# Reordering the start, the middle and the last tile of a gated-recurrence encoder block

**Trace summary.** One profiled execution on the slowest core, in us unless ns is written; L12 is line 12 of the kernel. 1 busy time (PEld: TensorE's weight loads), 2 busy tenths in 40 slices (PEclk: granted clock), 3 DMA queues, 4 the chain that ended last, 5 costly groups with the idle time before them and its releaser, 6 DMA issues.

```text
span 604.8 us, 10655 instructions; the slowest of 8 cores (592.5 to 604.8 us)
## 1 busy us (share of the span) xinstructions
PE 564.7 (93%) x2910; PEld 253.1 (42%) x2910; DVE 353.5 (58%) x610; ACT 348.4 (58%) x587; POOL 193.9 (32%) x192
## 2 busy tenths in 40 slices
PE   2869889999999999997999989999999999999986
PEld 0324444444444444443444434444444444444442
DVE  0377996986878566666334224544545536555567
ACT  5486778786777788887251623434443434444463
POOL 2010442343345452225232432331332332333110
PEclk9978999998999999999999979999999999999999
DMA  8987600049212776102901951135331143312423
GB/s 169 182 185 198 183 10 10 18 67 174 40 59 87 150 162 125 21 10 43 164 13 36 167 95 49 39 87 105 88 87 46 43 105 88 88 47 76 139 74 119
DMA packets 38888, 55.19 MB, mean 91 GB/s; under 512 B 27440, under 2 KB 27824, under 8 KB 37296
## 3 DMA queue, kind: packets, MB, share of 16 engines
q1 hardware_dynamic: 35088, 37.05, 22.6%
q0 software_dynamic: 3744, 17.47, 18.3%
HBM read 57.29 MB, written 8.39 MB: 109 GB/s over the span
## 4 chain that ended last, share of the span: by engine, by line
PE 76%; DVE 7%; DMA 6%; issue 5%; ACT 3%; POOL 1%; DVEq 0%; SPq 0%; POOLq 0%; ACTq 0%
PE bank L1197 50%; PE bank L1228 17%; DMA xC<-x 2%; PE bank L1218 2%; DVE cE L914 2%; DMA xT<-xT 1%; DMA ktB<-kT 1%; DMA WAq<-w_A 1%; PE bank L1273 1%; DVE hT L876 1%; PE bank L1259 1%; DVE yo L1120 1%; PE bank L1279 1%; PE bank L1245 1%; DVE Gst L973 1%
## 5 line engine op out<-in xcount | busy, mean ns | idle before, releaser
L421 POOL TENSOR_TENSOR ypT<-ta,tb 128x512 bf16<-128x512 f32 x32 | 40.5, 1265 | 104.8 <-DVE tb L1083 104.8
L1197 PE MATMUL bank<-hT,Wza 128*128 128x512 bf16 x256 | 60.9, 381 | 0.4 <-issue 0.3
L1197 PE MATMUL bank<-hT,Wzb 128*128 128x512 bf16 x256 | 61.1, 382 | 0.0
L382 POOL TENSOR_TENSOR U<-Gst,dec 128x512 bf16<-128x512 f32 (+1 forms) x30 | 25.7, 856 | 106.1 <-DVE Gst L973 91.3
L1197 PE MATMUL bank<-Wout,ypT 128*128 128x512 bf16 x256 | 59.2, 385 | 0.0
L1197 PE MATMUL bank<-Wg,x1T 128*128 128x512 bf16 x256 | 57.7, 379 | 0.0
L1080 DVE TENSOR_TENSOR ta<-ta,bank 128x512 f32<-128x512 f32 x32 | 22.0, 687 | 60.1 <-PE bank L1197 53.4
L825 ACT ACTIVATE tg<-bank 128x512 f32<-128x512 f32 x32 | 19.1, 598 | 51.8 <-PE bank L1197 51.5
L957 DVE TENSOR_TENSOR smk<-bank,maskcs 128x512 bf16<-128x512 f32 x32 | 22.0, 686 | 31.6 <-PE bank L1260 31.6
L1197 PEld LDWEIGHTS bank<-Wout,ypT 128*128 128x128 bf16 x256 | 25.1, 99 | 31.7 <-issue 4.2
L1197 PEld LDWEIGHTS bank<-hT,Wzb 128*128 128x128 bf16 x256 | 25.1, 98 | 30.6 <-issue 1.5
(11 more groups left out here) (147 smaller groups left out, 1130.5 us busy)
## 6 DMA issues: line engine op xcount, KB each, us to landing
xT<-xT SPq DMA_DIRECT2D x16, 512.0 KB, 7.6
xC<-x SPq DMA_DIRECT2D x16, 512.0 KB, 4.8
out<-yo SPq DMA_DIRECT2D x12, 512.0 KB, 3.2
stage<-w_ab SPq DMA_DIRECT2D x8, 512.0 KB, 5.8
Wza<-w_z POOLq DMA_DIRECT2D x2, 1024.0 KB, 10.8
Wzb<-w_z POOLq DMA_DIRECT2D x2, 1024.0 KB, 11.0
Wout<-w_out POOLq DMA_DIRECT2D x2, 1024.0 KB, 13.9
Wg<-w_g POOLq DMA_DIRECT2D x2, 1024.0 KB, 18.7
```

The source lines that it names most:

```text
L382: pool.tensor_tensor(out=U[G % 2][:, 0:nb, :], in0=Gst[:, 0:nb, :], in1=dec[S % 2][:, 0:nb, tt:tt + 1].to_broadcast([128, nb, 128]), op=AL ...
L421: pool.tensor_tensor(out=ypT[s % 2][:, fb, :], in0=ta[n % 2], in1=tb[n % 2], op=ALU.add).then_inc(g_yp, 1)
L1197: ins = pe.matmul(out, lhsT=l, rhs=r, start=(i == 0), stop=(i == n - 1))
```

**Timings so far.**

| what | before |
|---|---|
| time, median of 3 (lowest to highest) | 603.1 us (601.77 to 616.68) |
| the profiled execution: time, span | 606.37 us, 604.8 us |
| busy: TensorE, VectorE, ScalarE, GpSimd | 93%, 58%, 58%, 32% |
| the chain that ended last: TensorE, VectorE, DMA | 76%, 7%, 6% |
| TensorE busy 30 to 40 us, 40 to 50 us | 7.05 us, 8.30 us |
| granted TensorE clock 30 to 40 us, 40 to 50 us | 0.86, 0.67 |
| TensorE busy in the last 25 us | 18.68 us |

**Task.**

```python
h = rms_norm(x, norm_pre)                      # x: (8, 2048, 1024)
qA, fA, iA, gA, qB, kB, vB, gB, aB, zA, zB = split(h @ w_in)
forget = lb + (1 - lb) * sigmoid(fA)           # branch A: gated recurrence, 4 heads
o_a = head_rms_norm(chunked(silu(qA) * s, 1 - forget, iA, log(forget))) * silu(gA)
log_alpha = log_sigmoid(aB @ w_gla_up + b_gla) / 16      # branch B, 4 heads
o_b = head_rms_norm(chunked(qB * s, kB, vB, log_alpha)) * silu(gB)
y = sigmoid(zA) * (o_a @ w_branch_a) + sigmoid(zB) * (o_b @ w_branch_b)
x = x + rms_norm(y @ w_out, norm_post)
x = x + sigmoid(x @ w_ple_gate) * rms_norm(p @ w_ple, norm_ple)
```

**Change tried.** The head-norm sum of the tile before (`o_sums(G0 - 1)`) moves behind the first product of a unit; two of the logarithms that free its bank move in ScalarE's order. In the first row tile, GpSimd's addition to x's rows and ScalarE's cast move behind the unit, and the sum of tile 31 moves behind two products. The second slice's squares, logarithm and reciprocal root move ahead of ScalarE's gates, with other banks for the products. The 0/1 mask is written by GpSimd and no longer loaded; the identity, `wup` and the causal mask are loaded later; some weight loads move. The last half of the last tile is handled as two quarters.

```diff
-            sp.wait_ge(d_wq[0], 16)
-            sp.dma_start(out=mask01, in_=mask01_d).then_inc(d_m01, 16)
-            sp.dma_start(out=maskc, in_=maskc_d).then_inc(d_mc, 16)
...
             x_slice(1)
+            sp.dma_start(out=maskc, in_=maskc_d).then_inc(d_mc, 16)
...
             pool.memset(ones, 1.0)
+            pool.memset(mask01, 1.0).then_inc(g_m1, 1)
...
-            pool.dma_start(out=ident, in_=ident_d).then_inc(d_ident, 16)
...
-            pool.dma_start(out=wup, in_=wup_d).then_inc(d_wup, 16)
...
             pool.dma_start(out=WAv.rearrange("p a b -> p (a b)"), in_=wA_d[:, 12288:16384]).then_inc(d_wv, 16)
+            pool.dma_start(out=ident, in_=ident_d).then_inc(d_ident, 16)
+            pool.dma_start(out=wup, in_=wup_d).then_inc(d_wup, 16)
...
                 power(sty[t % 2][:, 3:4], sty[t % 2][:, 2:3], v_ym, t + 1, g_yr)
-                x1_rows(t)
+                if t >= 1:
+                    x1_rows(t)
                 summed(8 + 2 * t)
...
                 summed(9 + 2 * t)
+                if t == 0:
+                    x1_rows(0)
...
-            x_squares(1, range(0, 2))
+            x_squares(1, range(0, 4))
+            x_log(1)
+            x_rstd(1)
             q_gate(2, 0, 5)
             q_gate(3, 1, 6)
-            x_squares(1, range(2, 4))
             f_gate(2, 0, 0)
             f_gate(3, 1, 1)
-            x_log(1)
-            x_rstd(1)
...
+                if p == 13:
+                    o_log(26)
+                    o_rstd(26)
                 o_squares(G1)
...
-                cast_x1(t)
+                if t >= 1:
+                    cast_x1(t)
                 sum_gates(9 + 2 * t)
+                if t == 0:
+                    cast_x1(0)
...
-            project_side_by_side(1, ((WAf, 0, 0, p_f), (WAf, 1, 1, p_f), (WAq, 0, 2, p_q)))
+            pe.wait_ge(a_f, 2)
+            pe.wait_ge(a_xln, 2)
+            project_side_by_side(1, ((WAf, 0, 2, p_f), (WAf, 1, 3, p_f), (WAq, 0, 7, p_q)))
...
                 scores(G0)
+                unit(n0, True, (0,))
                 o_sums(G0 - 1)
-                unit(n0, True)
+                unit(n0, True, (1, 2, 3))
...
                     o_sums(30)
-                    unit(8, False, rest=False)
+                    unit(8, False, (0, 1))
                     o_sums(31)
...
-            gate_proj(15, (v_yn, 2 * 15 + 1))
+            gate_proj(15, (v_yn, 2 * 15 + 1), (0,))
+
+            for r in range(2):
+                if r == 0:
+                    pe.wait_ge(v_yn, 32)
+                else:
+                    pe.wait_ge(a_gt, 29)
+                mm_acc(bankf((1, 3)[r])[:, 0:256], [(x1T[1][:, k, :], Wg[:, k, 512 + 256 * r:768 + 256 * r])
+                                                   for k in range(8)]).then_inc(p_gt, 1)
```

More of the change, by code:

```diff
@@ L61, in build_nc @@
     maskc_d = din("maskc", [128, 128])
-    mask01_d = din("mask01", [128, 512])
     out_d = nc.dram_tensor("out", [T, D], F32, kind="ExternalOutput").ap()
@@ L196, in build_nc @@
                        for n in ("rr", "dl", "dec")]
-        d_ident, d_wup, d_mc, d_m01, d_vecs = [sem("d_" + n) for n in ("ident", "wup", "mc", "m01", "vecs")]
+        d_ident, d_wup, d_mc, d_vecs = [sem("d_" + n) for n in ("ident", "wup", "mc", "vecs")]
+        g_m1, g_m01 = sem("g_m1"), sem("g_m01")
         d_x = [[sem("d_x%d%d" % (s, c)) for c in range(4)] for s in range(4)]
@@ L345, in _ @@
             for t in range(12, 16):
-                for hf in range(2):
+                for hf in range(3 if t == 15 else 2):
                     hs = slice(hf * 512, (hf + 1) * 512)
+                    if t == 15 and hf >= 1:
+                        hs = slice(256 * hf + 256, 256 * hf + 512)
                     sp.wait_ge(v_out, 2 * t + hf + 1)
@@ L350, in _ @@
             sp.wait_ge(d_out[0], 16 * 10)
-            sp.wait_ge(d_out[1], 16 * 10)
+            sp.wait_ge(d_out[1], 16 * 11)
         @block.gpsimd
@@ L356, in _ @@
             pool.memset(ones, 1.0)
+            pool.memset(mask01, 1.0).then_inc(g_m1, 1)
+            pool.wait_ge(g_m1, 1)
+            pool.memset(mask01.rearrange("p (t i) -> p t i", t=4)[:, :, 0:1], 0.0).then_inc(g_m01, 1)
             pool.memset(epsc, EPS)
@@ L452, in _ @@
                     pool.memset(qT[0 if p == 6 else 1], 0.0).then_inc(g_qz, 1)
[L453 to L459, removed]
                 if p >= 2:
@@ L468, in _ @@
                 state_in(G1)
+                if 8 <= p < 12:
+                    h = (p - 8) // 2
+                    pool.wait_ge(p_v, 16)
+                    W, c, done = (Wza, 0, d_wza) if p % 2 == 0 else (Wzb, 8192, d_wzb)
+                    pool.dma_start(out=W[:, 4 * h:4 * h + 4].rearrange("p a b c -> p (a b c)"),
+                                   in_=wz_d[:, c + 4096 * h:c + 4096 * (h + 1)]).then_inc(done[h], 16)
                 if 6 <= p < 10:
@@ L490, in _ @@
                 summed(n0 + 1)
+                if p == 15:
+                    pool.wait_ge(p_v, 32)
+                    pool.dma_start(out=Wple.rearrange("p a b -> p (a b)"), in_=wple_d).then_inc(d_wple, 16)
+                    pool.wait_ge(p_o, 32)
+                    pool.dma_start(out=pT[0], in_=pT_d[0]).then_inc(d_pT[0], 16)
+                    pool.dma_start(out=Wg[:, 4:8].rearrange("p a b -> p (a b)"), in_=wg_d[:, 4096:8192]).then_inc(d_wg[1], 16)
                 summed(n0 + 2)
@@ L494, in _ @@
                 else:
[L495 to L500, removed]
+                    pool.dma_start(out=pT[1], in_=pT_d[1]).then_inc(d_pT[1], 16)
                 summed(n0 + 3)
@@ L676, in _ @@
             tile_decays(0)
-            f_gate(4, 2, 0)
-            f_gate(5, 3, 1)
-            out_gate(0, 3)
+            f_gate(4, 2, 2)
+            f_gate(5, 3, 3)
+            out_gate(0, 0)
             out_gate(1, 5)
             out_gate(2, 6)
-            out_gate(3, 7)
-            q_gate(4, 2, 2)
+            out_gate(3, 1)
+            q_gate(4, 2, 7)
             log_A(4, 2, 0)
@@ L758, in _ @@
                 n0 = 4 * (p - 14)
-                for G in (G0 - 2, G0 - 1):
-                    o_log(G)
-                    o_rstd(G)
+                if p == 15:
+                    o_log(28)
+                    o_rstd(28)
+                o_log(G0 - 1)
+                o_rstd(G0 - 1)
                 sum_gates(n0)
@@ L867, in _ @@
             row_gate(14, 1)
-            row_gates(15)
+            row_gate(15, 0)
+            for r in range(2):
+                act.wait_ge(p_gt, 32 + r)
+                act.wait_ge(v_out, 30)
+                act.activation(out=tg[:, 512 + 256 * r:768 + 256 * r], in_=bankf((1, 3)[r])[:, 0:256],
+                               func=AF.Sigmoid).then_inc(a_gt, 1)
         @block.vector
@@ L1003, in block_decayed @@
                 k_decayed(j, s, b, e)
-            dve.wait_ge(d_m01, 16)
-            dve.wait_ge(d_mc, 16)
+            dve.wait_ge(g_m01, 1)
             dve.wait_ge(v_s0, 1)
@@ L1022, in _ @@
             block_decayed(3, 0, 3, 1)
+            dve.wait_ge(d_mc, 16)
             mask_scores(0)
@@ L1156, in gated_rows @@
                     else:
-                        dve.wait_ge(v_x1, 2 * (t - 12) + hf + 1)
+                        dve.wait_ge(v_x1, 2 * (t - 12) + min(hf, 1) + 1)
                     dve.tensor_tensor(out=yo(t)[:, hs], in0=tg[:, hs], in1=xC(t)[:, hs],
@@ L1316, in _ @@
             x_sums(1)
-            pe.wait_ge(a_f, 4)
-            project_side_by_side(1, ((WAf, 0, 0, p_f), (WAf, 1, 1, p_f), (WAq, 0, 2, p_q)))
+            pe.wait_ge(a_f, 2)
+            pe.wait_ge(a_xln, 2)
+            project_side_by_side(1, ((WAf, 0, 2, p_f), (WAf, 1, 3, p_f), (WAq, 0, 7, p_q)))
             pe.wait_ge(d_wgt[0], 16)
-            project(WAg, 0, 0, 3).then_inc(p_g, 1)
+            pe.wait_ge(a_f, 3)
+            project(WAg, 0, 0, 0).then_inc(p_g, 1)
             pe.wait_ge(a_q, 3)
@@ L1326, in _ @@
             project(WAg, 2, 0, 6).then_inc(p_g, 1)
-            pe.wait_ge(a_xln, 2)
-            project(WAg, 3, 0, 7).then_inc(p_g, 1)
+            pe.wait_ge(a_f, 4)
+            project(WAg, 3, 0, 1).then_inc(p_g, 1)
             scores(0)
-            pe.wait_ge(a_f, 5)
+            pe.wait_ge(a_g, 1)
             v_rows(0, 0)
-            pe.wait_ge(a_g, 1)
+            pe.wait_ge(a_f, 6)
             project(WAq, 1, 1, 3).then_inc(p_q, 1)
@@ L1337, in _ @@
             scores(1)
-            pe.wait_ge(a_f, 6)
+            pe.wait_ge(a_g, 4)
             v_rows(1, 1)
@@ L1341, in _ @@
             states(0)
-            pe.wait_ge(a_g, 4)
+            pe.wait_ge(a_q, 5)
             x_sums(2)
@@ L1440, in x1_cols, with unit @@
                 ins.then_inc(p_xtr, 1)
-            def unit(n, after_v, first=True, rest=True):
+            def unit(n, after_v, products=(0, 1, 2, 3)):
                 s, fb = divmod(n, 8)
@@ L1450, in unit @@
                     pe.wait_ge(d_wzb[fb // 4], 16)
-                if first:
+                if 0 in products:
```

(22 more changed lines are left out.)

**After the run.** Faster: a run takes 1.2% less time than it did.

The kernel with the change takes 595.69 us in the median against 603.31 us, a ratio of 0.9877 with a 95% interval of 0.9849 to 0.9905: 7.4 us faster (5.7 to 9.1), within 2%.

What follows compares the result with a forecast made beforehand. The prediction took TensorE to bound the kernel, its matmuls filling 93% of the span. Terms of 2.5 to 3, about 2.5, about 3 and about 0.8 us summed to 9 us: 603.1 - 9 = 594 us, range 589.5 to 599.

Steps and rivals of the forecast that it cites:

- the other two terms: First row tile: x's rows no longer hold up a unit, about 3 us; TensorE's final half in quarters, about 0.8 us.
- TensorE's waits bound the kernel: Whole kernel: matmuls fill 93% of the span, so the change can win only where TensorE stands still.
- The start: Second slice's norm: logarithm before the Silu gates without its 1.28 us table load, squares earlier; 2.5 to 3 us.
- squares 1 to 2 us sooner through less traffic: Start: 0.4 MB less traffic ahead of x's second slice brings its squares forward by perhaps 1 to 2 us.
- The sums behind a unit's first product: Sums of outputs: with 1.9 us of matmul ahead, the longest wait, 2.8 us, shrinks under 1 us; about 2.5 us.
- The first rows of x behind a unit: x's first rows land in 15.0 us; GpSimd's addition (2.35 us) and the cast then hold up a unit; about 3 us.
- behind the unit they no longer do: First rows of x: placed behind the unit, GpSimd's addition and the cast no longer hold it up; about 3 us.
- The last half in quarters: Kernel's end: quarters shorten the closing chain of sigmoid, two VectorE passes of 0.69 us and a store; about 0.8 us.
- The way to a slower time: Later first row delays cast, copy and squares; TensorE waits at first gate product, clock low longer: 605 us; over 2% slower 0.04.

**Why the prediction was right: two terms held, two did not.**

Forecast were 9 us, from 603.1 to 594 us; 7.4 us came, to 595.7 us (ratio 0.9877). The main cause is two waits of TensorE that were cut, with the clock that one of them cost: with the start alone reordered the kernel took 3.0 us less (0.9951), and with the sums of outputs alone moved 2.65 us less (0.9956). The two ratios multiplied give 0.9907, 5.6 us, where the prediction counted 5 to 5.5 us. Of the 3.8 us forecast for the other two terms, 0 and 0.2 us were found. The remaining 1.8 us is smaller than the intervals can share out, and its cause stays open; in the profiled executions the slowest core's span fell by 5.1 us. That the total came so near to 9 us is in part luck.

- **TensorE's waits bound the kernel: right, but not the whole of it.** It was busy 93% of the span before and after, and parts that cut its waits moved the time. That only standing still can be won left out the clock: matmuls behind a wait ran slower, and this was won too.
- **The start, forecast 2.5 to 3 us: right, 3.0 us (1.7 to 4.1) with this part alone.** With the second slice's logarithm ahead of the gates the table load in front of it (1.28 us) went, and the first scores came about 3.1 us sooner on the cores whose weights land last. The step "squares 1 to 2 us sooner through less traffic" was too large: VectorE's began 0.8 to 1.0 us sooner on those cores. Over 1 us was given back to a wait for the transposed keys, so that about 2 us of the 3.1 us can be followed to branch B. The Trainium skill ("ScalarE: Activation LUTs", section "What ACT_TABLE_LOAD costs") puts a switch of tables at 1283 ns for the load and about 1380 ns more for a drain. The trace after agrees on the load only: a Sigmoid load began at 339.38 us and its activation at 340.68 us, 1.30 us in all.
- **The sums behind a unit's first product, forecast 2.5 us: right in size, for half the reason.** The step was that a product of 1.9 us ahead of the sum would fill its wait of 2.8 us. That wait fell to nothing, but logarithm, root and table load now delay the gate, and TensorE waits 1.03 us for it in each of the two pairs of tiles: of 2.95 us of waits for the root in these pairs (2.75 and 0.20 us) only 0.9 us stayed won. The rest is TensorE's clock. Behind the 2.75 us wait on the slowest core it fell to 0.50, the lower of its two levels, and sixteen matmuls took 5.50 us instead of 3.78 us. With two waits of 1.03 us it did not fall there on any core.
- **The first rows of x behind a unit, forecast 3 us: wrong, 0 us (ratio 1.0007).** Two things failed. The 3.0 us wait was that core's: in the second trace of the kernel before, the waits for these gates came to 0.3 to 2.3 us by core, and the worst core of each trace with this row tile unchanged had 2.3 to 3.3 us. And the step "behind the unit they no longer do" overlooked the second product that moved ahead of the sum of tile 31: without its 1.9 us of work behind the `Wout` product, TensorE waits 2.03 us for the gate on all cores. With the product left in place the later rows gave 1.1 us (0.9981, 0.9964 to 0.9998).
- **The last half in quarters, forecast 0.8 us: too large.** The last matmul came 4.9 us ahead of the end before and 4.7 us after (medians); no run has this part alone. VectorE was still busy with the half before, and two quarters cost it 0.42 us a pass against 0.69 us for one half, so 0.2 us was left.
- **Not in the sum: the later loads of the unit weights.** They ended the wait for the transposed keys (0 to 3.0 us by core); alone they gave 0.7 us, which the interval (0.9973 to 1.0005) doesn't tell from nothing.
- **The way to a slower time (TensorE waiting at the first product with `Wg`, the clock low for longer) did not come.** A wait like it was seen, the 2.03 us at a unit's fourth product in the first row tile, with the clock at 0.50 behind it on two cores of eight.

**What to carry to other kernels.**

Price a wait of the bounding engine with what follows it: a wait that pulls the clock down costs more than its length. Here two waits of 1.03 us in place of 2.95 us saved 0.9 us of waiting and, where the clock had fallen, about 1.7 us more. When work is moved to fill one wait, see which later wait it was filling until then. A wait read on one core is that core's; look at all of them before it goes into a sum for the slowest.

**What the hardware showed that was not expected.**

TensorE's granted clock fell from 1.00 to 0.50 (2.4 to 1.2 GHz) at a wait of 2.6 to 2.8 us on 31 of 40 cores, at the 2.03 us wait on 7 of 16, and at the 1.03 us waits on none of 16. Where it fell at the long wait, the next sixteen matmuls took 1.1 to 2.7 us more than their 3.45 us from start to start; on 15 of the 31 cores it was 1.7 us. Why it fell on some cores and not on others behind the same wait isn't shown.

With none of the 1 MB loads of the unit weights on its way, a transposed copy of the keys took 2.4 to 2.5 us to land. Issued 0.3 us ahead of such a load it took up to 7.3 us, and 0.7 us behind one up to 9.9 us. With the loads 9 to 14 us later, 3 us or more ahead of a copy, the longest took 6.9 us.
